# Another pair of PSUM banks for the last z gate ahead of the latent attention, first layer

## What was changed

`last_gate` takes its pair of banks as an argument. For the latent attention of the first layer the pair is 7 and 6, the first half of the tokens in 7 and the second in 6; everywhere else it stays 3 and 7. In the first layer the pair is now taken in the order in which it is written. Afterwards the counter of the rotation stands where it would have stood before the change. Counted through the schedule, the counter is even at each of the three last gates of the first layer, so the other two keep their order, 3 and then 7; in the second layer the counter is left as it was.

```diff
-        def last_gate(c0, c):
-
-            rot["banks"] = [3, 7]
+        def last_gate(c0, c, banks=[3, 7]):
+
+            at = rot["n"]
+            rot.update(banks=banks, n=at if len(QR) == 1 else 0)
             zgate(c0, c)
+            rot["n"] = at + len(QR)
...
         run(mla_q("w_uq", l, range(8), cqx, QR, qr_, Q, before, headed=headed))
-        last_gate(B0 + 672, 3)
+        last_gate(B0 + 672, 3, [7, 6] if l == 0 else [3, 7])
         attend(units_of(lambda h: (Q[0:96, h, :], K[0:96, h, :]), lambda v, h: V[:, v, 64 * h:64 * h + 64], [col3[:, i:i + 1] for i in range(5)], qk_ready, v_ready),
                finish_to(1), merge(0, y0, [tmp[:, 1, :]]), 192 if l == 0 else 96, 2 if l == 0 else 3)
```

## What the kernel has to compute

```python
h = rmsnorm(x, norm_g)
proj = h @ w_in
(a_q, a_k, a_v, a_f, a_z, b_cq, b_ckv, b_kr, b_z, c_q, c_k, c_v, c_z, gates) = split(proj)
y_a = causal_block_attention(a_q, a_k, a_v, 64 ** -0.5, log_cum)          # 8 heads of 64
qB  = (rmsnorm(b_cq, g_cq) @ w_uq)            # 8 heads of 64 + 32, the 32 are rotated by position
kvB = (rmsnorm(b_ckv, g_ckv) @ w_ukv)
y_b = causal_block_attention(q_b, k_b, v_b, 96 ** -0.5)                    # the latent attention
y_c = sliding_window_sink_attention(qc, kc, vc, sinks)
branches = [y_a * silu(a_z), y_b * silu(b_z), y_c * silu(c_z)]             # b_z: four chunks of 128
merged = sum(sigmoid(gates) * (branches @ w_branch))
return x + merged @ w_out
```

## Where the time went without the edit

| what | value |
|---|---|
| time, median of three runs | 2867.38 us |
| the profiled execution: time, span | 2868.77 us, 2867.0 us |
| TensorE matmuls busy | 2724.0 us, 95% |
| TensorE weight loads busy | 2315.1 us, 81% |
| VectorE busy | 1591.9 us, 56% |
| ScalarE busy | 1154.7 us, 40% |
| the chain that ended last, by engine | PE 83%, DVE 11%, ACT 4%, issue 2% |
| granted TensorE clock, mean of the span | 0.975 |

### Its profile

How to read it: one execution, slowest core, us unless ns; L and a number is a source line. 1 busy time by engine, 2 the same in 40 slices (tenths; PEclk the granted TensorE clock), 3 DMA queues, 4 the chain that set the end, 5 groups by cost and what they waited for, 6 DMA issues and landing times.

```text
span 2867.0 us, 39672 instructions
## 1 busy us (share of the span) xinstructions
PE 2724.0 (95%) x15260; PEld 2315.1 (81%) x15260; DVE 1591.9 (56%) x3412; ACT 1154.7 (40%) x2518; POOL 31.6 (1%) x32
## 2 busy tenths in 40 slices
PE   7999899999999999999998999999998699999998
PEld 7989889999888887878776777888775477788887
DVE  6365656555545555555578464443567955633446
ACT  3345332533333433343435453333345454533233
POOL 1000000000100000000000000000000000000000
PEclk9999999999999999999999999999999799999999
DMA  3201212122220211222321122333221111233332
GB/s 128 82 25 52 60 38 82 56 71 89 74 83 25 68 56 52 82 59 88 90 81 38 56 75 88 96 96 96 91 79 40 30 30 43 86 96 96 101 93 94
DMA packets 115260, 205.32 MB, mean 72 GB/s; under 512 B 13824, under 2 KB 23680, under 8 KB 114944
## 3 DMA queue, kind: packets, MB, share of 16 engines
q1 hardware_dynamic: 113920, 198.60, 22.9%
q10 hardware_dynamic: 1152, 4.20, 0.4%
HBM read 200.58 MB, written 2.10 MB: 71 GB/s over the span
## 4 chain that ended last, share of the span: by engine, by line
PE 83%; DVE 11%; ACT 4%; issue 2%; DMA 0%; SPq 0%; DVEq 0%; ACTq 0%
PE pp L2072 21%; PE pp L2074 20%; PE pp L2073 20%; PE pp L2144 6%; PE pp L2120 5%; PE pp L2132 3%; DVE wl L1638 2%; PE pp L2068 1%; PE pp L2069 1%; PE pp L2070 1%; ACT wh L1451 1%; PE pp L2092 1%; PE pp L2152 1%; PE pp L2101 1%; PE pp L2127 1%
## 5 line engine op out<-in xcount | busy, mean ns | idle before, releaser
L2072 PE MATMUL pp<-Hh,wh 128*128 128x512 f32 (+1 forms) x2304 | 857.7, 372 | 62.7 <-DVE wl L1638 21.2
L2073 PE MATMUL pp<-Hl,wh 128*128 128x512 f32 (+1 forms) x2304 | 796.3, 346 | 0.0
L2074 PE MATMUL pp<-Hh,wl 128*128 128x512 f32 (+1 forms) x2304 | 796.1, 346 | 0.0
L1638 DVE TENSOR_TENSOR wl<-raw,wh 128x512 fp32r<-128x512 f32 (+2 forms) x774 | 499.9, 670 | 415.6 <-ACT wh L1451 403.9
L1451 ACT ACTIVATE wh<-raw 128x512 fp32r<-128x512 f32 (+2 forms) x774 | 451.0, 605 | 345.2 <-PE pp L2074 288.6
L2072 PEld LDWEIGHTS pp<-Hh,wh 128*128 128x128 f32 x2304 | 443.4, 192 | 143.0 <-DVE wl L1638 27.7
L2073 PEld LDWEIGHTS pp<-Hl,wh 128*128 128x128 f32 x2304 | 444.4, 193 | 54.0 <-issue 6.2
L2074 PEld LDWEIGHTS pp<-Hh,wl 128*128 128x128 f32 x2304 | 442.3, 192 | 51.8
L2072 PE MATMUL pp<-Yh,wh 128*128 128x512 f32 (+1 forms) x1254 | 470.5, 375 | 3.7 <-DVE Yl L1658 2.0
L2074 PE MATMUL pp<-Yh,wl 128*128 128x512 f32 (+1 forms) x1254 | 448.4, 358 | 0.0
L2073 PE MATMUL pp<-Yl,wh 128*128 128x512 f32 (+1 forms) x1254 | 448.3, 357 | 0.0
(11 more groups left out here) (244 smaller groups left out, 2584.4 us busy)
## 6 DMA issues: line engine op xcount, KB each, us to landing
raw<-in_w SPq DMA_DIRECT2D x698, 256.0 KB, 2.6
raw<-in_w SPq DMA_DIRECT2D x36, 192.0 KB, 2.3
raw<-in_w SPq DMA_DIRECT2D x40, 128.0 KB, 2.0
out<-X SPq DMA_DIRECT2D x8, 256.0 KB, 2.0
con<-in_con ACTq DMA_DIRECT2D x1, 1576.0 KB, 11.4
X<-in_x SPq DMA_DIRECT2D x2, 528.0 KB, 5.7
X<-in_x ACTq DMA_DIRECT2D x2, 528.0 KB, 6.8
Z<-in_p ACTq DMA_DIRECT2D x2, 512.0 KB, 3.2
```

The source lines that it names most:

```text
L1638: e.tensor_tensor(part("wl", j), landing(j), part("wh", j).bitcast(F), ALU.subtract).then_inc(*dve.up("split", j))
L2072: e.matmul(it.ps, wh, xh, start=it.first, stop=False)
L2073: e.matmul(it.ps, wh, xl, start=False, stop=False)
L2074: e.matmul(it.ps, wl, xh, start=False, stop=it.end).then_inc(*pe.up())
```

## Forecast, written ahead of the run

TensorE was taken to bound the kernel, with at most 8.6 us to be had at the last gate. Of 7.4 us at the first scores 4.9 stay: 2867.4 - 4.9 = 2862.5 us, range 2857.5 to 2867.5.

## Timing with the edit

About level: a run takes 0.17% less time than it did.

The changed kernel takes 2863.73 us (median of 22 runs, 2852.19 to 2869.59) where the kernel before takes 2868.68 us (22 runs, 2856.91 to 2872.69): a ratio of 0.9983 with a 95% interval of 0.9975 to 0.9991. That is 4.95 us less. It is clear of noise, and small. The size is known less well than the sign: 13 further runs of the kernel before, made beside the first experiments, have a median of 2866.15 us, and against these the changed kernel is 2.42 us faster.

The account below looks back on a forecast made before the run.

Parts of the forecast that it names:

- The start of the gate: Latent attention's last gate, first layer: on banks 7 and 6 it waits only for its own `wl`, until about 288.5.
- The clock: Behind the 6.83 us idle, 18 matmuls at half clock, about 0.22 us each instead of 0.12: another 1.8 us.
- What is given back: Start of the latent attention: first scores 7.4 us earlier, third only 4.9, as VectorE has the same work.
- The two new waits: TensorE before the third scores: about 1.3 us for bank 7 and again 1.3 us for score bank 0.
- The rest of the kernel: Behind the third scores: VectorE has slack again and the rest only shifts, leaving 4.9 us gained.
- The rival: Inside the attention: short waits bring the clock down, costing 10 us less 4.9, about 2872 us; slower by over 0.3%: 0.04.

Follow-up runs that it names:

- a fifth: The changed kernel with the merge's products during the latent attention starting on banks 2 and 3 instead of 3 and 7, first run: stretch 38.44 us, 36.9 forecast.

## Looking back

### Why the prediction was right

The main cause: ahead of the last gate (the last chunk of b_z, 48 matmuls) TensorE stood still for 6.83 us until VectorE had read the rotated heads out of PSUM bank 3. In banks 7 and 6, free long before, the gate starts 5.55 us earlier. The splits named below are three instructions in which VectorE makes the low parts of the next weights; they come ahead of all that the change can move. With the new banks kept and only the wait for bank 3 put back, the stretch from these splits to the first output block of the latent attention took 41.74 us, against 41.70 before and 36.87 after the change, and the kernel's ratio to the kernel before was 0.9997 (0.9987 to 1.0007).

- **The start of the gate.** Forecast: it would wait only for the low part of its own weights (`wl`), until 288.5 in the time of the old trace. Measured: 287.98 in a trace that runs 0.63 us ahead at that point, so 288.6. The Trainium skill, PSUM — Partial Sum Buffer, section PSUM bank collisions raise a hardware error, has the rule to guard PSUM with semaphores by bank and quadrant of 32 partitions, in its simple version by bank, and not by address. The kernel keeps the simple version, and the trace agrees as far as it goes: the product waited 6.83 us for its bank and 1.29 us, for its weights, in another. No run here wrote to another part of a bank that was being read.
- **The clock.** Forecast: half clock behind the long idle time costs 1.8 us. Measured: with 40 useless matmuls in the idle time, and the old banks, the clock stayed at 1.00 and the stretch took 39.87 us instead of 41.70. So, taken in this order, 1.83 of the 4.83 us gained are the clock's and 3.0 us the wait's. The clock had fallen while TensorE did nothing (0.58 granted from 290.8 to 294.1 us) and stayed at 0.50, that is 1.2 GHz, for the gate's first 18 matmuls, 0.22 us each instead of 0.12.
- **What is given back.** Forecast: the first scores of the attention come 7.4 us earlier, the third only 4.9, since VectorE does the same work in the same order. Measured: 7.31 and 4.92 us. The read of the gate moved to 297.1 in the old trace's time (forecast 297.0), the read of the first scores ended at 300.3 (forecast 300.3). Giving the products of the merge other banks took away the wait for bank 7 and left the third scores at 12.47 and 12.49 us after the splits (12.48 in the changed kernel). Taking 1.80 us of copies from VectorE shortened the stretch by 1.82 us. So VectorE's queue sets the end, and bank 7 does not. Two waits of 0.49 us for ScalarE's tanh lie in that queue as well. The Trainium skill, PSUM — Partial Sum Buffer, section Engine vs sequencer instructions, calls VectorE's queue strictly first in, first out; the trace agrees: the read of the first scores, which TensorE had done by about 294.3, runs at 299.24, right behind the gate's last multiply.
- **The two new waits.** Forecast: 1.3 us each, for bank 7 and for the bank of the first scores. The timeline shows 0.96 and 1.04 us, but it counts idle time from the modelled end of the matmul ahead. Counted from where the next matmul could have started, 0.14 us behind the start of scores (295.60) and 0.12 us behind that of a product's matmul (298.39), both are 1.20 us (to 296.94 and to 299.71), and together they are the 2.39 us given back. So each was forecast 0.1 us too long. It did not touch the sum, as the end was taken from VectorE's chain (305.26 less 300.4 is 4.9) and not from the waits (7.4 less 2.6 is 4.8).
- **The rest of the kernel.** Forecast: it only shifts. 4.92 us at the third scores are 4.83 us at the first output block and 4.72 us at 689 us. Behind that the clock of the two traces differs and it is not shown. That the medians differ by 4.95 us, so close to 4.83, is in part luck: the interval reaches from 2.6 to 7.2 us, and 13 further runs of the kernel before put the difference at 2.42. The absolute time, 2862.5 forecast and 2863.73 measured, is off mostly because the kernel before, measured again over 22 runs, takes 2868.68 us and not 2867.38.
- **The rival.** It said that short waits in place of a long one bring the clock down inside the attention. In the changed kernel the clock is 1.00 over the whole stretch, so it did not happen. It was not empty, though: where other banks for the merge turned the waits of 0.96 and 1.04 us into a single one, one run of two had the clock at 0.70 behind it and lost 1.57 us.

### What to carry to other kernels

In a rotation of PSUM banks, look at which bank the product takes that follows a slow reader. Here the wait for the last reader cost its own length and then a stretch at half clock, and naming another pair of banks removed both without one matmul more. What is kept of that is bounded by the engine that does the reading: follow its queue to the next place where the waiting engine needs it, here from 7.3 us down to 4.9. A saving of 0.17% is seen within one trace, counted from a common event to a common event: four variants agreed with their forecast within 0.1 us there, and a fifth missed by 1.5 us, with a fall of the clock in the stretch. Single times of the whole kernel scatter by more than the effect.

### What the runs showed of the hardware that was not expected

- The same wait can bring the clock down or not: of two runs of one kernel, with waits of 2.26 and 2.24 us at the same place, the first was granted 0.70 in the 5.3 us around the next matmuls and the second 1.00. The third scores started 12.49 and 12.47 us after the splits; behind them the first run lost the time that made 38.44 us out of 36.87. The two runs were on different chips, so it is open whether the chip has a part in it.
- Where the clock falls elsewhere in the kernel goes with differences as large as this change makes: the same two runs, with the same instructions, took 2861.74 and 2856.64 us, 5.1 us apart, at a mean granted clock of 0.978 and 0.980, and only 1.57 us of that lie in this stretch. The profiled executions before and after differ by 12.3 us, at 0.975 and 0.980.
